# A mixer block with 32 experts: the places of the expert weights, the queues of their loads, and the end of the kernel

**Profile.** The page is one execution under the profiler, slowest core; times in us unless marked ns, Lnnn a source line. Parts: engine busy times, 40 slices in busy tenths (PEclk is TensorE's granted clock), DMA queues, the critical chain, the costliest instruction groups (busy, mean ns, idle before and its releaser), DMA issues.

```text
span 1210.0 us, 14762 instructions
## 1 busy us (share of the span) xinstructions
PE 1159.4 (96%) x6466; PEld 606.1 (50%) x6466; DVE 339.8 (28%) x655; ACT 260.4 (22%) x433; POOL 22.7 (2%) x40
## 2 busy tenths in 40 slices
PE   8999999999999999999999999899999999999985
PEld 8999999997343333333433333333333333333321
DVE  6587886663121110101121010101010101010101
ACT  6647567343011010000111010000000000000002
POOL 3000000201000000000000000000000000000000
PEclk9999999999999999999999999999999999999999
DMA  9944546768999999999999999999999999999993
GB/s 265 346 148 141 173 140 216 257 266 366 429 426 430 425 427 428 427 429 427 429 426 427 427 428 428 427 429 425 431 425 429 426 430 426 429 427 427 427 427 153
DMA packets 73643, 449.84 MB, mean 372 GB/s; under 512 B 6877, under 2 KB 47913, under 8 KB 48873
## 3 DMA queue, kind: packets, MB, share of 16 engines
q1 hardware_dynamic: 72784, 446.99, 90.2%
q0 software_dynamic: 656, 1.84, 0.6%
q10 hardware_dynamic: 136, 0.04, 0.0%
HBM read 447.80 MB, written 1.05 MB: 371 GB/s over the span
## 4 chain that ended last, share of the span: by engine, by line
PE 64%; DMA 31%; DVE 2%; ACT 2%; issue 0%; DVEq 0%; SPq 0%; ACTq 0%
DMA slot<-in_w_gate_up 31%; PE pj L1273 21%; PE pj L1100 17%; PE gb L1297 12%; PE gb L1260 3%; PE pt L1304 2%; PE s L1304 2%; PE pj L1285 1%; PE ga L1260 1%; PE gb L1290 1%; PE pj L1266 1%; DMA mix<-in_w_in 1%; ACT w_hi L454 1%; DVE w_lo L697 1%; PE s L1163 1%; PE pt L1176 0%
## 5 line engine op out<-in xcount | busy, mean ns | idle before, releaser
L1273 PE MATMUL pj<-slot,GL 128*64 128x512 f32 x2048 | 453.3, 595 | 30.9 <-DMA slot<-in_w_gate_up 30.9
L1273 PEld LDWEIGHTS pj<-slot,GL 128*64 128x64 f32 x2048 | 141.3, 137 | 326.4 <-issue 264.1
L986 DVE TENSOR_SCALAR x_sb<-pj 128x512 f32<-128x512 f32 x32 | 22.1, 692 | 730.5 <-PE pj L1273 730.5
L1297 PE MATMUL gb<-slot,x_sb 128*64 128x512 f32 x1024 | 226.8, 595 | 0.0
L1297 PEld LDWEIGHTS gb<-slot,x_sb 128*64 128x64 f32 x1024 | 70.7, 137 | 135.8 <-issue 135.8
L603 ACT ACTIVATE x_sb<-x_sb 128x512 f32<-128x512 f32 x32 | 20.2, 630 | 512.6 <-DVE x_sb L986 512.6
L1100 PE MATMUL pj<-hT_hi,w_hi 128*128 128x256 f32 x424 | 121.8, 287 | 0.0
L1100 PE MATMUL pj<-hT_hi,w_lo 128*128 128x256 f32 x424 | 119.8, 282 | 0.0
L1100 PE MATMUL pj<-hT_lo,w_hi 128*128 128x256 f32 x424 | 118.0, 278 | 0.0
L697 DVE TENSOR_TENSOR w_lo<-mix,w_hi 128x1024 fp32r<-128x1024 f32 x80 | 96.1, 1242 | 41.6 <-ACT w_hi L454 41.0
L454 ACT ACTIVATE w_hi<-mix 128x2048 fp32r<-128x2048 f32 x40 | 76.6, 1915 | 77.1 <-PE pj L1100 72.1
(11 more groups left out here) (308 smaller groups left out, 987.8 us busy)
## 6 DMA issues: line engine op xcount, KB each, us to landing
slot<-in_w_gate_up SPq DMA_DIRECT2D x128, 2048.0 KB, 44.5
slot<-in_w_down SPq DMA_DIRECT2D x63, 2048.0 KB, 43.6
mix<-in_w_in SPq DMA_DIRECT2D x28, 1024.0 KB, 8.3
mix<-in_w_lru_out SPq DMA_DIRECT2D x4, 1024.0 KB, 5.6
mix<-in_w_fox_out SPq DMA_DIRECT2D x4, 1024.0 KB, 5.1
mix<-in_w_o SPq DMA_DIRECT2D x4, 1024.0 KB, 6.1
slot<-in_w_down SPq DMA_DIRECT2D x2, 1024.0 KB, 45.9
x_sb<-in_x SPq DMA_DIRECT2D x2, 512.0 KB, 4.2
```

What stands on the lines that cost most here:

```text
L986: v.tensor_scalar(gate, pj[0][:, :], LIMIT, None, ALU.min).then_inc(gate_ready, 1)
L1273: last = mm(pj[q // 2][h:h + SLOTS, :], hg[:, c, i, :], w[:, q * 512:(q + 1) * 512], start=False, stop=(c == GU_CHUNKS - 1))
L1297: last = mm(gb[h:h + SLOTS, :], actT[:, f % 4, f // 4, :], w[:, a * D + q * 512:a * D + (q + 1) * 512], start=False, stop=(f == KT - 1))
```

**Timings so far.**

| | before |
|---|---|
| time, median of 3 runs | 1213.56 us (1212.93 to 1213.77) |
| profiled execution: time / span | 1211.97 us / 1210.0 us |
| TensorE busy | 1159.4 us (96%) |
| VectorE, ScalarE busy | 339.8 us (28%), 260.4 us (22%) |
| moved by DMA | 449.84 MB, mean 372 GB/s |
| mean granted TensorE clock | 0.996 |
| chain that ended last | PE 64%, DMA 31% |
| TensorE idle until expert weights landed | 30.9 us in 31 waits |

**Task.**

```python
h = rmsnorm(x, g_ffn)
logits = h @ w_router + b_router
top_v, top_i = lax.top_k(logits, 4)
combine = jnp.sum(one_hot(top_i, 32) * softmax(top_v)[..., None], axis=1)
for e in range(32):
    gu = h @ w_gate_up[e] + b_gate_up[e]          # (256, 1024) @ (1024, 2048)
    gate = jnp.minimum(gu[:, :1024], 7.0)
    up = jnp.clip(gu[:, 1024:], -7.0, 7.0)
    y = ((up + 1.0) * gate * sigmoid(1.702 * gate)) @ w_down[e] + b_down[e]
    out = out + combine[:, e:e + 1] * y
return rmsnorm(x + out, g_final)
```

**Change tried.** The 11 slots of 16 KB become 23 places of 8 KB a partition that lie side by side, one of them made from room that other small tiles gave up. The first round of loads is of 1 MB, each into one place as it comes free; four of them are issued during the mixer, before chunks 20, 24, 32 and 36. After that a load is 2 MB into two neighbouring places, but for the first load of the second round and the last two of all. Every second load that replaces a chunk of expert 8 to 28 (counted from 0) is issued by ScalarE, between its copies. The small loads that GpSimd issued (gate weights, expert biases, final gain) move to SyncE, the final gain behind all expert loads. At the end gate and up of expert 31 come ahead of down of expert 30, in the loads and on TensorE. The squares of the final norm are summed over 1024 columns at once, and the output is stored in four parts in place of two.

```diff
+ORDER = [(e, c) for e in range(N_EXP - 2) for c in range(EXP_CHUNKS)]
+ORDER += [(e, c) for lo, hi in ((0, GU_CHUNKS), (GU_CHUNKS, EXP_CHUNKS)) for e in (N_EXP - 2, N_EXP - 1) for c in range(lo, hi)]
+PLACE = {ec: q for q, ec in enumerate(ORDER)}
+SCRATCH = 1024
+N_PLACES = 23
+PAIR_AT = [1, 3, 5, 7, 9, 21, 19, 11, 13, 15, 17]
+FIRST = [0] + [p + i for p in PAIR_AT for i in range(2)]
+
+
+def plan():
+    loads = [(h, 1, p) for h, p in enumerate(FIRST)] + [(N_PLACES, 1, 0)]
+    for turn, h in enumerate(range(N_PLACES + 1, ALL_CHUNKS, 2)):
+        loads.append((h, 2, PAIR_AT[turn % len(PAIR_AT)]))
+    h, _, p = loads.pop()
+    return loads + [(h, 1, p), (h + 1, 1, p + 1)]
+
+
+LOADS = plan()
+AFTER, COUNT, LOAD_OF, PLACE_OF, TOTAL = [], [], {}, {}, [0] * N_PLACES
+_last = {}
+for _i, (_h, _n, _p) in enumerate(LOADS):
+    AFTER.append(max((_last.get(_p + _m, -1) for _m in range(_n))))
+    TOTAL[_p] += 1
+    COUNT.append(TOTAL[_p])
+    for _m in range(_n):
+        _last[_p + _m] = _h + _m
+        LOAD_OF[_h + _m], PLACE_OF[_h + _m] = _i, _p + _m
+ON_ACT = [i for i, after in enumerate(AFTER) if i % 2 and EXP_CHUNKS * 8 <= after < EXP_CHUNKS * 29]
+EARLY = {20: 0, 24: 1, 32: 2, 36: 3}
...
-        slab_bytes = 24 * BUF + PADDED
+        slab_bytes = 25 * BUF + PADDED
...
+        in_order = ["spare", "spare2", "lg", "k", "v", "q", "mix0", "mix1", "mix2", "mix3", "mix4", "xc", "mix7",
+                    "whi0", "wlo0", "r", "i", "whi1", "wlo1", "mix5", "mix6", "hl", "lp"]
...
-        slot_at = [k_at, q_at, mix_at[0], mix_at[2], hl_at, lp_at, mix_at[4], mix_at[6], whi_at[0], r_at, whi_at[1]]
-        assert len(slot_at) == N_SLOTS
-        slot = [alias(f"slot{i}", [P, 2 * CHUNK], F32, at) for i, at in enumerate(slot_at)]
-        END_SLOT = EXP_PIECES
-        yo = slot[END_SLOT][:, 2048:4096].rearrange("p (t d) -> p t d", t=TT)
+        assert [place_at[p] for p in FIRST] == [at[n] for n in (
+            "spare", "spare2", "lg", "k", "v", "q", "mix0", "mix1", "mix2", "mix3", "mix4", "hl", "lp", "mix5", "mix6", "xc",
+            "mix7", "whi0", "wlo0", "r", "i", "whi1", "wlo1")]
+        slot = [alias(f"slot{i}", [P, CHUNK], F32, p) for i, p in enumerate(place_at)]
+        pairs = {i: alias(f"pair{i}", [P, 2 * CHUNK], F32, place_at[i]) for i in sorted({p for _, n, p in LOADS if n == 2})}
+        spill = 7
+        yo = slot[5].rearrange("p (t d) -> p t d", t=TT)
...
+        junk = [slot[0][:, D:2 * D], yo[:, 1, :]]
...
+        actT = gate.rearrange("p (j h s) -> p j h s", h=2, s=SLOTS)
+        actT_late = alias("actT_late", [P, 512], F32, bias_at)[:, :].rearrange("p (j h s) -> p j h s", h=2, s=SLOTS)
+        Y = flat(x_sb)[:, 1536:2048]
...
+        def source(h, n):
+            e, c = ORDER[h]
+            return chunk_src(e, c) if n == 1 else piece_src(e, c // 2)
...
-            def load_expert_piece(q):
-                s = SLOT_OF[q]
-                if USER_BEFORE[q] is None:
-                    free_after[slot_at[s]]()
+            free_after[xc_at] = lambda: (sp.wait_ge(m_hi_ready, 5), sp.wait_ge(m_lo_ready, 5))
+            free_after[whi_at[0]] = free_after[wlo_at[0]] = lambda: sp.wait_ge(chunk_done, MIX_CHUNKS - 1)
+            for last_used in (r_at, i_at, whi_at[1], wlo_at[1]):
+                free_after[last_used] = lambda: sp.wait_ge(chunk_done, MIX_CHUNKS)
+
+            def load_expert(load):
+                h, n, p = LOADS[load]
+                if AFTER[load] < 0:
+                    free_after[place_at[p]]()
                 else:
-                    sp.wait_ge(chunk_done, MIX_CHUNKS + 2 * USER_BEFORE[q] + 2)
-                (load_piece if q + 1 < ALL_PIECES else load_last_piece)(q // EXP_PIECES, q % EXP_PIECES, s)
+                    sp.wait_ge(chunk_done, MIX_CHUNKS + AFTER[load] + 1)
+                sp.dma_start(view(n, p), source(h, n)).then_inc(loaded[p], 16)
...
-                if c == C_WO:
-                    load_expert_piece(0)
+                if c in EARLY:
+                    load_expert(EARLY[c])
...
-            for q in range(1, ALL_PIECES):
-                load_expert_piece(q)
+                if c == 7:
+                    sp.wait_ge(gatew_zeroed, 1)
+                    for w, bd in ((w_rg, wrg_bd), (w_ig, wig_bd)):
+                        heads = w.rearrange("(j two) i o -> two i j o", two=2)
+                        for h in range(2):
+                            sp.dma_start(bd[HD * h:HD * h + HD, :, HD * h:HD * h + HD], heads[h]).then_inc(gatew_loaded, 16)
+
+            load_expert(len(EARLY))
+            for i in range(4):
+                sp.dma_start(bgu_raw[i * N_EXP:(i + 1) * N_EXP, :].rearrange("e (q n) -> e q n", q=2),
+                             b_gate_up.rearrange("e (q h n) -> h e q n", q=2, h=2)[i // 2]).then_inc(late_loaded, 16)
+            for i in range(4):
+                sp.dma_start(bdn_raw[i * N_EXP:(i + 1) * N_EXP, :], b_down[:, i // 2 * 512:(i // 2 + 1) * 512]).then_inc(late_loaded, 16)
+            for load in range(len(EARLY) + 1, len(LOADS)):
+                if load not in ON_ACT:
+                    load_expert(load)
+            sp.wait_ge(chunk_done, MIX_CHUNKS + N_PLACES + 1)
+            sp.dma_start(gfin_b, g_final.rearrange("(a n) -> a n", a=1).broadcast_to([P, D])).then_inc(gfin_loaded, 16)
...
-                sp.wait_ge(final_ready, 2 * t + 2)
-                sp.dma_start(out[0, t * P:(t + 1) * P, :], yo[:, t, :]).then_inc(out_stored, 16)
-            sp.wait_ge(out_stored, 16 * TT)
+                for h in range(2):
+                    sp.wait_ge(final_ready, 2 * t + h + 1)
+                    sp.dma_start(out[0, t * P:(t + 1) * P, h * 512:(h + 1) * 512],
+                                 yo[:, t, h * 512:(h + 1) * 512]).then_inc(out_stored, 16)
+            sp.wait_ge(out_stored, 16 * TT * 2)
...
+            g.wait_ge(logits_ready, HEADS)
+            g.wait_ge(s_psum, HEADS)
...
-            g.wait_ge(chunk_done, MIX_CHUNKS + 2 * LAST_USER[END_SLOT] + 2)
-            g.dma_start(gfin_b, g_final.rearrange("(a n) -> a n", a=1).broadcast_to([P, D])).then_inc(gfin_loaded, 16)
...
+            def load_after(first, last):
+                for load in ON_ACT:
+                    if first <= AFTER[load] < last:
+                        h, n, p = LOADS[load]
+                        act.wait_ge(chunk_done, MIX_CHUNKS + AFTER[load] + 1)
+                        act.dma_start(view(n, p), source(h, n)).then_inc(loaded[p], 16)
+
             act.wait_ge(bdn_split, 1)
             hg_copy(0)
-            for n in range(N_EXP):
+            for n in range(N_EXP - 1):
                 sigmoid_of(n)
                 if n % 2 and n + 1 < N_EXP:
                     hg_copy(n // 2 + 1)
-                actT_copy(n)
+                actT_copy(n, actT_late if n == N_EXP - 2 else actT)
                 if n % 2 == 0:
                     if n:
                         act.wait_ge(scattered, TT * n)
                     selWT_copy(n // 2)
-                if n == N_EXP - 1:
-                    act.wait_ge(flag_ready, 1)
-                    over = act.value_load(flag_i[0:1, 0:1], min_val=0, max_val=1)
-                Y_copy(n)
+                load_after(n * EXP_CHUNKS, n * EXP_CHUNKS + GU_CHUNKS)
+                if n < N_EXP - 2:
+                    Y_copy(n)
+                    load_after(n * EXP_CHUNKS + GU_CHUNKS, (n + 1) * EXP_CHUNKS)
+            sigmoid_of(N_EXP - 1)
+            act.wait_ge(chunk_done, MIX_CHUNKS + ALL_CHUNKS - DN_CHUNKS)
+            act.activation(Y, gb[:, :], ACT.Identity).then_inc(y_ready, 1)
+            actT_copy(N_EXP - 1)
+            act.wait_ge(flag_ready, 1)
+            over = act.value_load(flag_i[0:1, 0:1], min_val=0, max_val=1)
+            Y_copy(N_EXP - 1)
...
-                for h in range(2):
-                    act.activation(junk, acc[t][h][:, :], ACT.Square,
-                                   accum_out=stat[:, 40 + 2 * t + h:41 + 2 * t + h]).then_inc(sumsq3, 1)
-                    act.wait_ge(sumsq3, 2 * t + h + 1)
-            for t in range(TT):
-                act.wait_ge(sum3_ready, t + 1)
+                act.activation(junk[t], acc_pair[t][:, :], ACT.Square, accum_out=stat[:, 66 + t:67 + t]).then_inc(sumsq3, 1)
+                act.wait_ge(sumsq3, t + 1)
...
-                dve.wait_ge(sumsq3, 2 * t + 2)
-                v.tensor_tensor(stat[:, 66 + t:67 + t], stat[:, 40 + 2 * t:41 + 2 * t], stat[:, 41 + 2 * t:42 + 2 * t],
-                                ALU.add).then_inc(sum3_ready, 1)
...
+            def chunk_of(n, c):
+                h = PLACE[n, c]
+                load = LOAD_OF[h]
+                if h == LOADS[load][0]:
+                    pe.wait_ge(loaded[PLACE_OF[h]], 16 * COUNT[load])
+                first, n_halves, p = LOADS[load]
+                return {1: slot, 2: pairs}[n_halves][p][:, bass.ts(h - first, CHUNK)]
...
+                if n == N_EXP - 2:
+                    break
...
+            pe.wait_ge(actT_ready, N_EXP - 1)
```

(121 more changed lines are left out.)

**Effect.** Run time stayed within half a per cent, down by 0.38%.

The changed kernel takes 1208.15 us (median of 7 executions, 1205.53 to 1210.2), beside 1212.93 us for the kernel before (7 executions, 1211.77 to 1213.77): a ratio of 0.9962, 95% interval 0.995 to 0.9974, 4.8 us less. Its executions spread over 4.7 us, those of the kernel before over 2.0.

What follows compares the result with a forecast made beforehand. From about 300 us on the kernel was taken to be bound by the DMA engines, full at 428 GB/s. Savings of 2.95 + 1.2 + 1.7 + 2.2 = 8 us gave 1205.5 us, range 1199 to 1210.

Steps and rivals of the forecast that it cites:

- Two queues feed the same 16 busy engines; I count nothing either way.: Middle of the kernel, DMA rate: issuing expert loads on two queues was counted as no gain and no loss.
- Ring, 2.95 us: Start of the experts: one more place holds 1 MB more (2.45 us), first place back one chunk sooner (perhaps 0.5 us).
- final gain, 1.2 us: Loads: the final gain (0.5 MB) moves behind the weights, saving 1.2 us.
- Order of the last experts, 1.7 us: End: down of expert 30 can end 6.3 us ahead of the last bytes, about 4.5 us follow them; saves 1.7 us.
- Norm and stores, 2.2 us: Final norm and output: one pass of squares per token tile in place of two, and smaller last store; saves 2.2 us.
- The strongest rival, a rate 2% lower with two queues, 1217 us: 600 us with two queues: late loads, engines dry at times, 2% lower rate costs 12 us; chance of slower 0.08.

**Why the prediction was right, and which of its steps missed.**

The prediction was 1205.5 us, a saving of 8, in a range of 1199 to 1210; the first measurement is 1208.15, a saving of 4.8. Direction and range held, the likeliest value was 2.65 us off. The changed kernel was measured twice, at 0.9962 and 0.995 of the kernel before, and profiled in executions of 1205.53 and 1207.19 us (first and second profile).

The main cause of what was measured is the last 50 us, and the traces show it piece by piece. The final norm with one pass of squares for each token tile saves 2.2 us: the stretch behind the last copy of down's result fell from 11.9 to 9.7 us, and with the old norm put back alone it was 11.9 again. Gate and up of expert 31 ahead of down of expert 30 hides a wait of 1.99 us for the last activation: with the order put back alone the wait was there again, and the stretch from the last pair of gate and up of expert 30 to the end was 1.8 us longer. The times agree but do not settle it alone: the two kernels took 0.9968 and 0.9965 of the kernel before, 2.2 and 1.8 us above the second measurement of the changed kernel, 0.7 and 0.4 above the first. Those two terms make 4.0 us; by subtraction the ring and its loads together bring the rest, 0.8 to 2.1 us by the two measurements, because the second queue takes back most of what the ring gives.

- **"Two queues feed the same 16 busy engines; I count nothing either way."** This is the step that failed. The rate is indeed the same, 427 to 429 GB/s from 330 us on with one queue and with two. But when each load lands is not. With all expert loads on SyncE's queue the kernel took 0.9926 of the kernel before (1205.54 us, spread 1.5 us), with two queues 0.9962 and 0.995 (spread 4.7 and 3.8 us). With two queues TensorE waited for up to 2.5 us at a time (second profile; 1.6 in the first) where it waits for up to 1.2 with one, and behind five of the seven waits of 1.9 us or more in the second profile it ran at the lower clock, in the last case for about 3 us. Nearly everywhere that is regained, since the DMA engines set the pace. The last time, at 1152 to 1156 us, it is not: some 48 us follow that no load paces. There the long wait and the slow pair put TensorE 3.5 us behind the kernel that gave ScalarE's loads up after expert 19 (1157.9 against 1154.4). Of that, 1.7 us are left between the spans (1205.5 and 1203.8) and 1.6 between the medians; 1.24 us of the rest is a wait for down's weights that the earlier one has later on. The clock alone is worth about that much: in the first profile of the changed kernel the same pair started at 1152.56 us and took 3.65 us, in the second at 1152.65 us and 5.24 us, and the spans are 1.7 us apart.
- **Why the loads of the second queue come late** is in part open. The Trainium skill says, in "DMA: Bandwidth & Descriptors", section "Issuing engines are not separate DMA queues", that DMAs of the scalar, sync and gpsimd engines run on the same 16 DMA engines and interleave. The traces agree, by the equal rate. But ScalarE also issued late, between its copies: the load of the last pair of expert 30 went out 3.6 us after its place was free, together with SyncE's next load. And the 2 MB loads of down that ScalarE issued landed 30.2 us after their issue (median), those of SyncE 41.2, so the order of landing is not one order any more. No run had two queues that both issue at once when a place is free, so how much is the sharing and how much the late issue is not shown.
- **Ring, 2.95 us, and final gain, 1.2 us.** Oversized; no run separates the two. The order of frees was forecast, its phase was not. By the plan of the loads, those of 2 MB that begin at an odd chunk free up one chunk late, and the fourth waits for the first chunk of down, behind the activation. The DMA engines stood nearly still from 292 to 295 us, with a share of 0.06 and less, and between 290 and 300 us they moved 208 GB/s where they had moved 250; between 310 and 330 us it was 391 GB/s (403 in the second profile) where it had been 430. Together that is 1.0 to 1.2 MB, or 2.3 to 2.8 us at the full rate. With the first eight replacing chunks loaded one by one the later window moved 410 GB/s, so the size of the loads is not all of it, and the time did not change (0.9949 against 0.995). At the other end the DMA engines ran out of work at about 1190 us, and at 1191 in the kernel before. The last pair of expert 30 could start at 1150.71 us with one queue at the end, against 1151.45 in the kernel before: 0.7 us, not 4.
- **Order of the last experts, 1.7 us.** The size held in the traces (1.8 us), the reason only in part. The sum had TensorE finish down of expert 30 as its last bytes came. In the changed kernel TensorE was behind the bytes by then, and what the order hides is the activation of expert 31, 1.99 us.
- **Norm and stores, 2.2 us.** Measured 2.2 us, in the trace (9.7 us in place of 11.9). All of it is the norm: from VectorE's last work to the end of the span it is 3.0 us with the smaller stores and was 3.1.
- **The strongest rival, a rate 2% lower with two queues, 1217 us.** The rate did not fall. Its first half, loads that land late for TensorE, is what happened, and the price was 2 to 4 us and not 12, as the DMA engines kept their rate.

With all loads on one queue the kernel took 1205.54 us, where 1205.5 was forecast. That is in part luck. By the trace of the kernel with ScalarE's loads ended early (span 1203.8, against 1210.0), the ring gave 0.7 us and the norm and stores about 2.0; the other 3.5 of the 6.2 us between the spans come mainly of the wait for the activation and of the waits for weights behind that pair (3.1 us before, 1.24 then).

**What to carry to other kernels.**

Where the DMA engines are full, a second issuing queue adds no bandwidth, and it can change which load lands first, the more so if the second issuer is busy and comes late to a place that is free. One queue did better here for loads that are consumed in order, and most of that was won by going back to one queue for the last part alone (0.9936 of the kernel before, against 0.9926 with one queue throughout); two prompt issuers were not tried. A lost clock or a late piece costs nothing in a stretch that another engine paces, and up to its full length just ahead of a stretch that its own engine paces. When a sum is right in total, check its terms in the trace: here one was hidden by another.

**What the runs showed of the hardware.**

- Behind waits of about 2 us TensorE's clock fell to its lower level in about half of the cases. In four traces with two queues up to the end there are 31 waits for weights of 1.9 us or more between 730 and 1160 us; behind 17 of them the next 16 matmuls took 5.0 to 5.4 us, behind the other 14 they took 3.65 us. What decides between the two is not shown. The first profile of the changed kernel, whose longest wait for weights is 1.60 us, has a clock of 0.997 in place of 0.991. Of the 13 executions of the changed kernel in its two measurements, the three with a clock of 0.997 took 1205.5 to 1207.4 us and the six with 0.992 or less 1207.2 to 1210.2. The Trainium skill, "TensorE: Matmul & The Clock Gate", section "What's actually happening", gives the two levels, 1.2 and 2.4 GHz; the windows at 0.50 and 1.00 agree.
- A long stream of loads does not stop all at once: in the kernel before, the mean share of the DMA engines is 0.50 from 1186 to 1191 us, at 208 GB/s, after 1.01 at 427 to 429 GB/s up to 1180. So the full rate does not tell when the last loads are complete. Whether some engines finish ahead of others or all slow down, the mean share does not say.
